# The last 69 picks that VectorE accumulates in expert layer 0 go to TensorE instead

**Trace summary.** One profiled execution on the slowest core, in us unless ns is written; L12 is line 12 of the kernel. 1 busy time (PEld: TensorE's weight loads), 2 busy tenths in 40 slices (PEclk: granted clock), 3 DMA queues, 4 the chain that ended last, 5 costly groups with the idle time before them and its releaser, 6 DMA issues. The chain is left out here.

```text
span 2669.9 us, 24714 instructions
## 1 busy us (share of the span) xinstructions
PE 2259.8 (85%) x7264; PEld 1239.9 (46%) x7264; DVE 1813.7 (68%) x4325; ACT 1113.0 (42%) x3039; POOL 895.4 (34%) x802
## 2 busy tenths in 40 slices
PE   7999799999887988888888877699787888888776
PEld 3776445543453324444444443477663333333222
DVE  3745988876668666868687867571637666666655
ACT  1352558754535343434343434211314444444443
POOL 0000444443344434444444444000204444444431
PEclk8999899999899999899999999899998999999999
DMA  8423999999999999999999999584049999999995
GB/s 324 158 87 105 367 418 419 406 421 420 397 418 420 420 420 419 415 419 414 418 412 420 414 417 411 210 308 136 1 163 409 427 427 427 426 427 427 426 427 230
DMA packets 146247, 949.67 MB, mean 356 GB/s; under 512 B 16448, under 2 KB 22080, under 8 KB 43712
## 3 DMA queue, kind: packets, MB, share of 16 engines
q0 software_dynamic: 112608, 834.72, 75.4%
q1 hardware_dynamic: 33504, 113.37, 11.6%
HBM read 946.98 MB, written 1.05 MB: 355 GB/s over the span
## 5 line engine op out<-in xcount | busy, mean ns | idle before, releaser
L1120 PE MATMUL pY<-uv,diag 128*128 128x512 f32 x2796 | 1369.5, 625 | 306.3 <-ACT diag L1180 304.5
L1032 POOL DMA_INDIRECT uv<-uv_dram,idx x768 | 869.9, 1133 | 1321.3 <-PE pY L1120 826.0
L1340 DVE SCALAR_TENSOR_TENSOR uv<-uv,H 128x1024 f32<-128x1024 f32 x768 | 940.3, 1224 | 534.1 <-DMA uv<-uv_dram,idx 532.0
L1120 PEld LDWEIGHTS pY<-uv,diag 128*128 128x128 f32 x2796 | 511.9, 195 | 1043.6 <-ACT diag L1180 572.0
L1170 ACT ACTIVATE gelu<-dots 128x1 f32<-128x1 f32 x768 | 155.1, 202 | 979.7 <-DVE uv L1340 978.6
L1180 ACT ACTIVATE diag<-cst,coef 128x128 f32<-128x128 f32 x699 | 280.6, 401 | 65.7 <-ACT coef L1174 1.9
L1174 ACT ACTIVATE coef<-gelu,gate 128x1 f32<-128x1 f32 x768 | 226.3, 295 | 28.1 <-ACT gelu L1170 0.4
L1055 PE MATMUL pqs<-h2T,wring 128*128 128x256 f32 x576 | 133.5, 387 | 11.3 <-PEq L168 7.4
L1055 PEld LDWEIGHTS pqs<-h2T,wring 128*128 128x128 f32 x576 | 111.8, 195 | 39.4 <-issue 25.1
L127 PE MATMUL plh<-h1T,wring 128*128 128x256 f32 x512 | 117.5, 391 | 11.8 <-PEq L168 7.4
L127 PEld LDWEIGHTS plh<-h1T,wring 128*128 128x128 f32 x512 | 99.9, 197 | 27.1 <-issue 8.2
(11 more groups left out here) (395 smaller groups left out, 2119.0 us busy)
## 6 DMA issues: line engine op xcount, KB each, us to landing
wring<-peer_q_dram SPq DMA_DIRECT2D x36, 512.0 KB, 11.0
arena<-ada_w_dram POOLq DMA_DIRECT2D x8, 2048.0 KB, 9.7
wring<-w_in_dram SPq DMA_DIRECT2D x24, 512.0 KB, 3.6
aw<-ada_w_dram POOLq DMA_DIRECT2D x6, 2048.0 KB, 10.4
uv<-uv_dram,idx POOLq DMA_INDIRECT x768, 14.8
arena<-ada_w_dram SPq DMA_DIRECT2D x12, 1024.0 KB, 9.1
arena<-hg_zz_dram SPq DMA_DIRECT2D x16, 512.0 KB, 7.9
wring<-hg_zz_dram SPq DMA_DIRECT2D x16, 512.0 KB, 9.9
```

What stands on the lines that cost most here:

```text
L1032: nc.gpsimd.indirect_dma_start(out=uv[:, n % SLOTS, :], out_offset=None, in_=t[f"uv{l}"], in_offset=bass.IndirectOffsetOnAxis(ap=idx[:, s ...
L1120: last = nc.tensor.matmul(pY[:, b, half * 512:(half + 1) * 512], diag[:, multiplied(n) % DIAGS, :], uv[:, n % SLOTS, D + half * 512:D + (h ...
L1340: v.scalar_tensor_tensor(out=uv[:, j, 0:D], in0=uv[:, j, 0:D], scalar=1.0, in1=H2[:, own, :], op0=ALU.mult, op1=ALU.mult, accum_out=dots[: ...
```

**Old kernel.**

| | before |
|---|---|
| median of 3 runs | 2678.91 us |
| profiled execution | 2672.03 us, span 2669.9 us |
| PE busy | 2259.8 us (85%) |
| DVE busy | 1813.7 us (68%) |
| ACT busy | 1113.0 us (42%) |
| POOL busy | 895.4 us (34%) |
| HBM read | 946.98 MB, 355 GB/s over the span |
| gathers (queue q0) | 834.72 MB, 75.4% of 16 engines' span |
| VectorE's adds, L1301 | 65 of 83.3 us together |
| pick matmuls, L1120 | 2796 recorded, 1369.5 us |

**Computes.**

```python
def peer_ffn(h, w_q, sub_keys, u, v):             # 8 heads, 128 keys per half, 16384 experts
    q = (x @ w_q).reshape(n, 8, 2, 128)
    s = jnp.einsum('nhpd,hpkd->nhpk', q, sub_keys)
    sv, si = lax.top_k(s, 16)
    # 16 x 16 sums of the two halves, the best 16 of them
    top_s, pos = lax.top_k(cand, 16)
    eidx = jnp.take_along_axis(cidx, pos, axis=-1)
    gate = jax.nn.softmax(top_s, axis=-1)
    act = jax.nn.gelu(jnp.einsum('nd,nhkd->nhk', xb, u[eb]), approximate=False)
    return jnp.einsum('nhk,nhkd->nd', gb * act, v[eb])
```

**Patch.** The threshold from which picks may be put on VectorE moves from 148 to 512, past the last pick. `on_vector` is then never true: all 512 picks of layer 0 get a diagonal from ScalarE and two matmuls on TensorE. With it go the `add` of each such pick, the first `tensor_scalar` of each block's sum, the waits on `s_added`, and the addition of `Y` to `pY` in `take`, which becomes a copy.

```diff
-    VECTOR_FROM, KEPT = 148, 4
+    VECTOR_FROM, KEPT = 512, 4
```

**Forecast.** The prediction took the gathers on full DMA engines to bound the changed stage, with VectorE's and TensorE's work hidden. Its terms summed to 0 to 2 us less, giving 2677.5 us, likely between 2671 and 2685 us.

**After the run.** About level: a run takes 0.21% less time than it did.

The kernel after the change takes 2673.89 us (median of 20 runs, 2668.96 to 2677.04), the one before 2678.88 us (20 runs, 2672.95 to 2683.70): ratio 0.9979, 95% interval 0.9973 to 0.9986, about 5 us less. The two profiled executions are on the far sides of their kernels' runs, 2672.03 us before and 2676.72 us after, so the sign of the difference cannot be read from their spans. What the change did to the gathers' stage can.

A forecast was written before the change was run, and what follows sets the result against it.

The forecast's parts named there:

- The gathers bound the stage: Layer 0's gather stage: DMA engines at a share of 1.01, 415 to 417 GB/s, with or without VectorE's adds; bytes unchanged.
- VectorE's 83 us of adds are hidden, so taking them away brings nothing: Layer 0's gathers: removing 65 adds of 1.28 us from VectorE gains nothing, since transfers hide its time.
- TensorE's 88 us more stay hidden: Layer 0's gathers: 138 added matmuls of 0.638 us raise TensorE from 170 to about 187 us per 200, still hidden.
- The slots that are free sooner bring nothing: GpSimd's gather issue: slots free some 3 us sooner, but about six gathers are already in flight, so no gain.
- The tail moves by 1 or 2 us at most: End of layer 0: the last pick goes through TensorE in either kernel, so at most 1 or 2 us change.
- TensorE falls behind and the time is 2690 us: Dense side work: late slots idle DMA; an eighth of 88 us shows, 2690 us; slower by over 0.2% given 0.11.

**Why the prediction was right in its range and wrong in two of its terms.**

The prediction was 2677.5 us, 1.4 us below the kernel before, because VectorE's adds were taken to be hidden behind the gathers. The time became 2673.89 us, 5 us below (ratio 0.9979, 0.9973 to 0.9986). The side was right and so was the range of 2671 to 2685 us, but the gain was more than twice the 0 to 2 us of its sum: it lies just beyond the 0.2% within which the time was put with a chance of 0.75. Over all runs, 113 of the kernel before and 32 of the kernel after, the difference of the means is 4.2 us.

**The main cause is VectorE's multiply-adds themselves, not the slots that they held and not TensorE's new work.** With the moved picks accumulated by no engine, 69 of 512 missing from the sum, the kernel took 2672.63 us; with VectorE's multiply-adds put back there as throw-away work on other data it took 2678.75 us, as long as the kernel before (2678.88 us). With VectorE's adds kept and all picks given to TensorE as well, the full gain did not come: 2675.03 us, ratio 0.9997 (0.9986 to 1.0009) to the kernel before beside it. Four traces without VectorE's adds have 1424.9 to 1425.4 us from the first gather of layer 0 to the norm behind the layer; five of the six with them have 1426.7 to 1428.0 us, and one, of the kernel before in an unusually short execution, 1425.4 us.

- *The gathers bound the stage.* Right: the DMA engines stayed at a share of 1.01 and 417 GB/s from 1000 to 1200 us, with the adds and without.
- *VectorE's 83 us of adds are hidden, so taking them away brings nothing.* This term failed. It was put at 0 and measured 4 to 5 us, some 5 or 6% of the 83. A DMA share of 1.01 shows that the engines always have work; rounded to a hundredth, it cannot show whether a stage of 1425 us takes 2 us more, and it says nothing of what comes behind.
- *TensorE's 88 us more stay hidden.* They stayed hidden: with all of that work left out, and no adds either, the kernel took 2672.63 us, no more than about 1 us less than with it. But the term was mis-sized, and that it came close was luck. It counted two matmuls of 0.638 us for each pick. From 800 to 1600 us the kernel before has 941 records of these matmuls for 236 diagonals, four for each pick, and 473.2 us of busy time, 2.0 us for each pick. By that the 69 picks make 138 us, and TensorE would have been busy some 197 us in 200, more than the 191 us that it reached from 400 to 600 us while the gathers kept their rate, on which the argument rested. Measured were 276 records more, but only 93.9 us (1463.4 us against 1369.5), and 182.91 us of 200 where 187 had been estimated, because every record became shorter: 0.476 us of busy time each against 0.490, at a granted clock of 0.99 against 0.96 from 690 to 1600 us.
- *The slots that are free sooner bring nothing.* Right, though GpSimd's wait did not get shorter: from 800 to 1600 us its 190.0 us of waiting for the adds went, and its waits for TensorE's matmuls grew from 201.4 to 450.0 us. With the slots of the same picks released late again, and no adds, the kernel took 2674.56 us and layer 0 1425.0 us, as after the change.
- *The tail moves by 1 or 2 us at most.* Right: from the start of the last dot product to the norm behind the layer it took 11.4 and 12.3 us before, 10.7 us after. In the one of 12.3 us the matmuls of the last two picks took 5.55 us, against 4.48 us after, part of them at half clock.
- *TensorE falls behind and the time is 2690 us.* This did not happen; its idle time before the picks' matmuls was still 73.9 us of 800 (138.9 before).

How the 4 to 5 us are spread is shown only in part. Layer 0, from its first gather to the norm behind it, is on average 1.9 us longer in the six traces with VectorE's adds (1427.1 us) than in the four without (1425.2 us). Of this 1.1 us lie ahead of the start of the last dot product (1415.6 against 1414.4 us), so while the gathers run the adds are almost as well hidden as predicted; 0.8 us are tail, 10.9 to 12.3 us with the adds and 10.7 us in all four traces without. From the first gather of layer 1 to the end all ten traces take 667.5 to 668.3 us, and ahead of layer 0's first gather the change does nothing. What is left of the gain can therefore lie only in the stretch between the norm and the first gather of layer 1, which the change does not touch, or in the choice of the executions that were compared.

In the pair that differs by VectorE's throw-away work, layer 0 is 2.6 us longer with it (1428.0 against 1425.4), 1.1 us ahead of the last dot product and 1.5 us in the tail, where the matmuls of the last two picks took 5.51 us, part of them at half clock, against 4.47. Another 3.0 us lie between the norm and the first gather of layer 1 (308.8 against 305.8), where both run the same instructions and TensorE's granted clock from 1700 to 2000 us was 0.90 against 0.92. But that stretch varies from 302 to 309 us among the traces, and not by the adds alone: with them it was 302.4 and 303.3 us as well. Whether VectorE's adds make the low clock there more frequent is open; ten traces do not settle it, and the granted clock of whole executions, 0.952 with the throw-away work and 0.954 without on the average of 12 runs each, differs too little. Open is also whether VectorE's time costs less when TensorE has every pick: put back there, it brought 2675.78 us, about 2 us, with an interval (0.9982 to 1.0005) that holds 5 us too; doubled there, it brought 2678.98 us. And the way in which the multiply-adds lengthen a stage at full DMA share was not found: it is not the late release alone, and whether they act by the time that they hold VectorE or by what they read and write in SBUF was not separated.

**What to carry to other kernels.**

A busy engine behind a saturated DMA is nearly hidden, not wholly: 83 us of VectorE cost 4 to 5 us of 2679 here, about 1 us of it while the gathers ran. Before a difference of 0.2% is explained from two traces, ask how far the executions of one kernel differ in stretches that the change does not touch: here it took 271.6 to 275.8 us up to the first gather, and the stretch from the norm behind layer 0 to the first gather of layer 1 took 302 to 309 us. Before a count of instructions is multiplied by the mean time of one, look how many records the trace has for each, and whether they overlap: here a pick had four records and not two, and 2.0 us of busy time and not 1.3. A kernel that does the suspected work on other data, does not hold a slot for it and throws its result away separates an engine's work from all that hangs on it; set it beside the kernel that leaves the work out.

**What the runs showed of the hardware.**

GpSimd's issue of a gather takes longer when VectorE is busier, although GpSimd computes nothing for VectorE. From 800 to 1600 us one issue takes 1198 ns on average before the change and 1136 ns after, and 1132 ns in the kernel in which neither engine accumulates the moved picks; with VectorE's multiply-adds put back there as throw-away work it takes 1184 ns:

```profile
L1032 POOL DMA_INDIRECT uv<-uv_dram,idx x289 | 342.2, 1184 | 458.4 <-PE pY L1120 421.5 <-issue 25.7 <-DVE si L1243 5.7
```

The Trainium skill, "SBUF — State Buffer", section "Who interferes with whom", says that a VectorE instruction with two SBUF inputs contends with a GpSimd instruction that reads SBUF. The adds have two such inputs and the issue reads its indices from SBUF, so the rows agree with it in direction, by about 50 ns per gather. With all picks on TensorE, throw-away multiply-adds raise it from 1136 to 1156 ns, and twice as many to 1197 ns. No run here shows that this is how the microseconds are lost; GpSimd waits for TensorE to free a slot for more than half of that stretch (421.5 us of 800).

The spread of one kernel's time goes in good part with TensorE's half clock. The stretch from the norm behind layer 0 to the first gather of layer 1, which has the same instructions in all ten traces, takes 308.8 to 309.3 us in the three traces with a granted clock of 0.90 or 0.91 from 1700 to 2000 us, 304.3 to 306.4 us in the four with 0.92, 302.4 and 306.2 us in the two with 0.93, and 303.3 us in the one with 0.94.
